# Second norm of a transformer block: half of the second gate tile is multiplied right behind the last transposes

**Trace summary.** How to read it: one execution, slowest core, us unless ns; L and a number is a source line. 1 busy time by engine, 2 the same in 40 slices (tenths; PEclk the granted TensorE clock), 3 DMA queues, 4 the chain that set the end, 5 groups by cost and what they waited for, 6 DMA issues and landing times. The chain is left out here.

```text
span 1919.7 us, 27106 instructions
## 1 busy us (share of the span) xinstructions
PE 1856.3 (97%) x9178; PEld 1558.0 (81%) x9178; DVE 1239.5 (65%) x2309; ACT 831.7 (43%) x1569; POOL 291.0 (15%) x295
## 2 busy tenths in 40 slices
PE   6999999999999998989999999999999999999997
PEld 4888888888888887867787887878888888888886
DVE  5466766556676677764445767699556665566665
ACT  5556556667776667333333221352213322133223
POOL 2311111111111100122310000012111221112211
PEclk9999999999999999989999999999999999999999
DMA  7422222212232211323336543102111211112112
GB/s 242 132 69 76 67 79 69 80 45 79 55 89 77 67 61 45 109 77 111 109 139 201 154 146 112 55 22 66 56 53 44 66 44 60 50 44 66 44 44 99
DMA packets 152158, 158.59 MB, mean 83 GB/s; under 512 B 8084, under 2 KB 131092, under 8 KB 149768
## 3 DMA queue, kind: packets, MB, share of 16 engines
q1 hardware_dynamic: 149848, 156.94, 26.7%
q10 hardware_dynamic: 2224, 0.56, 0.1%
HBM read 121.76 MB, written 28.64 MB: 78 GB/s over the span
## 5 line engine op out<-in xcount | busy, mean ns | idle before, releaser
L210 PE MATMUL ps<-h_hi,w_hi 128*128 128x512 f32 x884 | 359.5, 407 | 6.2 <-DVE h_lo L2336 2.9
L212 PE MATMUL ps<-h_hi,w_lo 128*128 128x512 f32 x884 | 345.8, 391 | 0.0
L211 PE MATMUL ps<-h_lo,w_hi 128*128 128x512 f32 x884 | 345.7, 391 | 0.0
L2305 DVE TENSOR_TENSOR residual<-residual,ps 128x512 f32<-128x512 f32 x240 | 162.9, 685 | 122.2 <-PE ps L212 114.1
L210 PEld LDWEIGHTS ps<-h_hi,w_hi 128*128 128x128 f32 x884 | 166.9, 189 | 39.4 <-DVE h_lo L2336 3.6
L212 PEld LDWEIGHTS ps<-h_hi,w_lo 128*128 128x128 f32 x884 | 166.3, 188 | 36.7
L211 PEld LDWEIGHTS ps<-h_lo,w_hi 128*128 128x128 f32 x884 | 166.9, 189 | 29.1
L788 POOL TENSOR_TENSOR w_lo<-w_raw,w_hi 128x256 fp32r<-128x256 f32 x138 | 102.0, 770 | 549.8 <-ACT w_hi L815 515.2
L2206 ACT ACTIVATE w_hi<-bias 128x512 fp32r<-128x512 f32 x60 | 38.0, 633 | 311.9 <-POOL bias L2089 244.5
L2089 POOL TENSOR_TENSOR bias<-w_raw 128x512 f32<-128x512 f32 x20 | 28.1, 1406 | 729.8 <-PE ps L212 313.1
L210 PE MATMUL ps<-w_down_hi,act_hi 128*128 128x512 f32 x352 | 137.0, 389 | 0.3 <-issue 0.3
(11 more groups left out here) (331 smaller groups left out, 4246.8 us busy)
## 6 DMA issues: line engine op xcount, KB each, us to landing
w_raw<-in_w_in SPq DMA_DIRECT2D x60, 512.0 KB, 5.4
w_raw<-in_w_gate_up SPq DMA_DIRECT2D x44, 512.0 KB, 3.7
k_stack<-k_stack SPq DMA_DIRECT2D x24, 512.0 KB, 5.5
gates_scratch<-gate_sigmoid SPq DMA_DIRECT2D x24, 512.0 KB, 3.6
gate_in<-gates_scratch SPq DMA_DIRECT2D x24, 512.0 KB, 3.7
w_down_raw<-in_w_down SPq DMA_DIRECT2D x11, 1024.0 KB, 4.9
x_all<-in_x SPq DMA_DIRECT2D x8, 512.0 KB, 8.2
bias<-bias_a_scratch SPq DMA_DIRECT2D x4, 1024.0 KB, 5.9
```

What stands on the lines that cost most here:

```text
L210: nc.tensor.matmul(out, w_hi, x_hi, start=first, stop=False)
L211: nc.tensor.matmul(out, w_hi, x_lo, start=False, stop=False)
L212: return nc.tensor.matmul(out, w_lo, x_hi, start=False, stop=last)
L2305: nc.vector.tensor_tensor(res[:, t, cols], res[:, t, cols], src, ALU.add).then_inc(added, 1)
```

**Timings so far.**

| what | value |
|---|---|
| median of 3 runs | 1926.64 us (1923.76 to 1928.05) |
| the profiled execution, its own time | 1921.45 us |
| its span in the trace | 1919.7 us |
| TensorE matmul (PE) busy | 1856.3 us, 97% |
| VectorE (DVE) busy | 1239.5 us, 65% |
| ScalarE (ACT) busy | 831.7 us, 43% |
| GpSimd (POOL) busy | 291.0 us, 15% |
| mean granted TensorE clock | 0.993 of full speed |

**Computes.**

```python
x = x + merged @ w_out[l]
h = _rmsnorm(x, norm_ffn_g[l])
gt, up = jnp.split(h @ w_gate_up[l], 2, axis=-1)     # 1024 x (2 * 2816)
x = x + (jax.nn.silu(gt) * up) @ w_down[l]
return _rmsnorm(x, final_norm_g)
```

**Patch.** The high and low parts of G1 get a place of their own: the third quarter of `act_hi` and `act_lo`, which held weights of the output projection before and holds block sum t3 afterwards. So G1 waits for the last output of the output projection and no longer for G0's products. Its split on ScalarE moves ahead of the second half's square root, and its split on VectorE behind the second half's scaling. TensorE multiplies G1 for half 0 directly behind the second half's transposes, and the rest follows in the old order: G0 and U0 for half 1, G1 for half 1, U1. The first `silu` moves ahead of `h_high(1)`. VectorE starts the sums of t3 only when both halves of G1 are done, since t3's place is then free.

```diff
--- before.py
+++ after.py
@@ -1952,6 +1952,8 @@
 
         w_hi = {kind: gu_hi[:, kind % 2, :] for kind in (G0, U0, G1, U1)}
         w_lo = {kind: gu_lo[:, kind % 2, :] for kind in (G0, U0, G1, U1)}
+
+        w_hi[G1], w_lo[G1] = act_hi[:, 2, :], act_lo[:, 2, :]
         FIRST = [(G0, 0), (U0, 0), (G1, 0), (U1, 0)]
         SLABS_OUT = 2 * OUT_GROUPS
         FIRST_SLABS = [(kind, i, SLABS_OUT + n, (SLABS_OUT + n) % 2, (SLABS_OUT + n) // 2) for n, (kind, i) in enumerate(FIRST)]
@@ -2112,8 +2114,10 @@
 
         def slot_free(eng, kind):
 
-            if kind in (G1, U1):
-                eng.wait_ge(gate_ready if kind == G1 else up_ready, 2)
+            if kind == G1:
+                eng.wait_ge(down_ready, OUTS * OUT_GROUPS)
+            if kind == U1:
+                eng.wait_ge(up_ready, 2)
 
         @block.scalar
         def _(act):
@@ -2123,11 +2127,12 @@
                 slot_free(act, kind)
                 nc.scalar.activation(w_hi[kind], w_raw[:, raw, :], ACT.Copy).then_inc(w_hi_done, 1)
 
-            def silu_part(i, j):
-                for half in range(2):
-                    n = 4 * i + (2 * j + half)
-                    act.wait_ge(gate_ready, n + 1)
-                    if not isinstance(i, int) or i or j:
+            def silu_part(j, halves=(0, 1)):
+
+                for half in halves:
+                    n = 2 * j + half
+                    act.wait_ge(gate_ready, 2 * half + j + 1)
+                    if j:
                         act.wait_ge(hid_done, n - 1)
                     nc.scalar.activation(silu[:, half, :], bank(ps, half), ACT.Silu).then_inc(silu_done, 1)
 
@@ -2180,7 +2185,9 @@
             take_squares(range(4, 6), 0)
             h_high(0)
             take_squares(range(6, 8), 0)
+            split_hi(FIRST_SLABS[2])
             take_root(1, 0)
+            silu_part(0, [0])
             h_high(1)
             def t_hi(block, whole, sums_done, at):
                 for part in range(T_PARTS):
@@ -2233,12 +2240,11 @@
                 act.wait_ge(hid_done, n + 2)
                 nc.scalar.activation(act_hi[:, j, HALF:T], up_sum, ACT.Copy).then_inc(hid_hi, 1)
 
-            silu_part(0, 0)
-            split_hi(FIRST_SLABS[2])
+            silu_part(0, [1])
             t_hi(t1, t1_sum, t_sums, T1_AT)
             hid_part(0, 0, 0)
             split_hi(FIRST_SLABS[3])
-            silu_part(0, 1)
+            silu_part(1)
             t_hi(t2, t2_sum, t_sums, T2_AT)
             d_hi(0)
             t_hi(t3, t3_sum, t_sums, T3_AT)
@@ -2385,6 +2391,7 @@
             add_group(group, [15])
             stats(1, 0)
             scale(1, range(4))
+            split_lo(FIRST_SLABS[2])
             h_low(1, range(KT))
             def combine(parts, part, base, whole, steps=None):
 
@@ -2470,12 +2477,12 @@
             sum_t3 = lambda part: combine([(1, h22[0]), (0, h12[0]), (1, h22[1]), (0, h12[1])], part, T2_AT[1] + 3 * part, t3_sum)
             sum_t1(0)
             sum_t1(1)
-            split_lo(FIRST_SLABS[2])
             dve.wait_ge(t_sums, T1_AT[1])
             sum_t2(0)
             hid_part(0, 0, 0)
             split_lo(FIRST_SLABS[3])
             sum_t2(1)
+            dve.wait_ge(gate_ready, 4)
             sum_t3(0)
             sum_t3(1)
             for part in range(T_PARTS):
@@ -2665,10 +2672,11 @@
             up(FIRST_SLABS[0], 0, gate_ready, [0])
             up(FIRST_SLABS[1], 2, up_ready, [0])
             turn(1, range(KT))
+            up(FIRST_SLABS[2], 0, gate_ready, [0])
             pe.wait_ge(h2_lo, 2 * KT)
             up(FIRST_SLABS[0], 0, gate_ready, [1])
             up(FIRST_SLABS[1], 2, up_ready, [1])
-            up(FIRST_SLABS[2], 0, gate_ready)
+            up(FIRST_SLABS[2], 0, gate_ready, [1])
             up(FIRST_SLABS[3], 2, up_ready)
 
             def pair_body(i, last):
```

**Predicted.** The prediction took TensorE to bound this stretch, with VectorE late at GATE_A. It summed 1926.6 + 2.6 (later GATE_A) + 2.5 (clock) = 1931.7 us and predicted 1931.5 us, 80% range 1927 to 1934.

**After the run.** Change in run time: +0.17%.

| | median | runs |
|---|---|---|
| kernel before | 1925.81 us | 20 |
| changed kernel | 1929.62 us | 20 |
| ratio, after to before | 1.0017, 95% interval 1.001 to 1.0025 | |

The change makes the kernel a little slower: by about 3.3 us (0.0017 of 1925.8), with an interval of 1.9 to 4.8 us. The two medians lie 3.8 us apart, within that interval. The profiled execution after took 1929.81 us.

The account below looks back on a forecast made before the run.

Parts of the forecast that it names:

- The gap behind the transposes is filled: Between the last transposes and the next product, G1's early half fills TensorE's 1.98 us gap, with no matmul added or removed.
- VectorE late at GATE_A: At GATE_A, VectorE's split of its weights ends at 1288.6; GATE_A starts 2.6 us later, after 4.5 us of idle TensorE.
- The clock falls: Behind the 4.5 us idle gap at GATE_A, slow matmuls cost about 2.5 us; a little likelier than not.
- a clock that stays up: Over the new gap at GATE_A the clock keeps its upper level, leaving only the 2.6 us: 1929.2 us.
- the naive reading: Were VectorE in time at GATE_A after all, the filled gap behind the transposes would give 1924.7 us.

**Why the kernel became slower, and what the prediction had right and wrong.**

**The main cause.** The new half slab stands ahead of U0's second half in TensorE's order, so U0's product comes 5.5 us of matmuls later, less the 2 us gap that is filled. VectorE's list is fixed in order, and an early item in it is the product with U0's second half: it idles 3.80 us there, where it had been busy, and everything behind that moves back, down to the split of the weights for GATE_A, the first product of the next tile. TensorE, which has saved 2 us, waits 4.46 us for that split. GATE_A starts 2.38 us later than before. A second price is the clock: in the trace of the changed kernel GATE_A's matmuls, behind that idle time, took 4.39 us and not 2.72. With VectorE's idle time filled with work that it does later anyhow, and nothing else changed, GATE_A started 0.3 us earlier than before, and the ratio to the kernel before went from 1.0017 to 0.9993 (interval 0.9981 to 1.0004): the whole loss was gone.

**The gap behind the transposes is filled: right.** The 1.98 us wait is gone from the trace, and no matmul was added. The prediction held that this gain is more than lost again.

**VectorE late at GATE_A: right, in size too.** Forecast were a start 2.6 us later after 4.5 us of idle TensorE, from three durations of the kernel before (U0's product at its new place, 2.3 us to U1's split, 18.3 us of VectorE's list). Measured were 2.38 and 4.46 us, and the two stretches of VectorE's list took 2.3 and 18.3 us in the changed kernel too.

**The new place of G1 was left out.** The prediction reckoned only with the order of TensorE's products. That VectorE may start t3's sums only when G1 is done is a second bound, which lay close behind: G1 ended about 0.45 us before VectorE came to these sums (ScalarE's `silu` of G1's second half starts at 1277.52, the sums at 1277.97). With G1 in another quarter, where the first of these sums needs no wait, GATE_A started at the same 52.94 us, so it did not bind. With the new place but the old order it did: VectorE waited 4.92 us for G1, and the ratio was 1.0044.

**The clock falls: right, but its full price went into the sum.** After the wait of 4.46 us the granted clock was 0.68 from 1292 to 1294 us, and the last of GATE_A's matmuls were fast again; with G1 in another quarter, behind the same wait, it shows 0.50 from 1290 to 1292 us, the lower of the two levels of 1.2 and 2.4 GHz. With matmuls that nobody reads in the gap it stayed at 1.00 in the one trace taken, and GATE_A took 2.86 us, not 4.39: the idle time is the cause. The Trainium skill's "TensorE: Matmul & The Clock Gate", in Part 1 on the clock gate, says that the default state is throttled and activity releases it, and that the number of slow matmuls differs between runs of the same kernel. The traces agree as far as they go: two kernels with the same work at this place took 4.39 and 5.29 us for GATE_A behind the same wait of 4.46 us, the second with G1 in another quarter.

The forecast held a fall to be only a little likelier than not, but added the whole price of one, 2.5 us, read from a stretch behind 8 us of idle time. That is the step that failed, and with it the forecast sum: 2.6 + 2.5 = 5.1 us, where the runs show 3.3 us (1.9 to 4.8). One fall cost 1.67 us in the changed kernel's trace and 2.57 us within GATE_A with G1 in another quarter. If GATE_A's 2.38 us hold in every run, some 0.9 us are left for the clock on average (3.3 less 2.4; an estimate), less than either trace shows. In how many of the 20 runs the clock fell there is not known. The forecast's other case, a clock that stays up, gave 1929.2 us; the median of 1929.62 us lies next to it, but that does not show that the clock stayed up, for in the profiled run, at 1929.81 us, it fell. The forecast also started from 1926.6 us, the median of three runs, where 20 runs gave 1925.81. So the time lies inside the forecast range with GATE_A's delay foreseen in size, and the clock's share of the time not.

**What the naive reading would have had.** That filling the gap gives 2 us at the end did not come true with any of the orders of VectorE that were tried. With VectorE's idle time used and half of the low parts put off behind GATE_A, GATE_A started 2.2 us earlier than in the kernel before, without a wait. The trace still ended 1.1 us later than that of the kernel before, both counted from the first product of G0, and the ratio was 0.9995 (0.9984 to 1.0007). TensorE waited 2.29 us at UP_B, the sixth product of the same tile, for VectorE's sums: the put-off work had made VectorE's list up to these sums 3.4 us longer, and in the kernel before they are ready just as TensorE comes to UP_B. How much a shorter list of VectorE up to GATE_A and UP_B would give was not tried.

**What to carry to other kernels.**

Before work is moved into a gap of the bound engine, follow what it pushes back: a product that another engine waits for, in a list with fixed order, can cost more than the gap was worth, and the bill comes at the next place where the bound engine needs that list. Such a place shows in the trace of before as a split or sum that ends just ahead of its use (here 0.6 us ahead of it at GATE_A, and just in time at UP_B). The mend that worked here is to put into the other engine's new idle time what it would do later anyhow. Putting work off moved the wait to a later product.

**What the runs showed of the hardware that was not expected.**

Behind gaps of about 2 us the clock fell in some traces and not in others. After a wait of 1.98 us that follows 32 transposes the granted clock stayed at 1.00 in the kernel before; with G1's new place but TensorE's old order the same wait left it at 0.50, with 7 slow matmuls. At UP_B it fell behind a wait of 2.28 us when the lows of t1 and t2 were put behind GATE_A (0.66 from 1327 to 1332 us), and stayed at 1.00 behind 2.29 us when only those of t2 were. Where it fell, gap and slow matmuls together cost 1.7 to 1.8 times the gap: 7 matmuls took 3.13 us at the one place and 9 took 3.64 us at the other, against 0.227 us each at full clock.

VectorE's low parts took longer beside GpSimd's work. With only t2's lows put behind GATE_A, VectorE has these two pairs of 128x1024, the low parts of t2 and of t3:

```profile
1294.06 3.46 DVE L2412 TENSOR_TENSOR merged_half<-merged,merged_half 128x1024 fp32r<-128x1024 f32 x2
...
1298.63 2.35 DVE L2412 TENSOR_TENSOR act_lo<-act_lo_sum,act_hi 128x1024 fp32r<-128x1024 f32 x2
```

and GpSimd this operation beside the first pair and none beside the second:

```profile
1294.27 2.17 POOL L2100 TENSOR_TENSOR w_raw<-w_raw,bias 128x512 f32<-128x512 f32 x1
```

In the kernel before the pair for t3 stands beside that operation of GpSimd, and takes the longer time:

```profile
1292.44 3.46 DVE L2403 TENSOR_TENSOR act_lo<-act_lo_sum,act_hi 128x1024 fp32r<-128x1024 f32 x2
...
1292.64 2.17 POOL L2098 TENSOR_TENSOR w_raw<-w_raw,bias 128x512 f32<-128x512 f32 x1
```

So the same pair took 3.46 us beside GpSimd and 2.35 us without it, and t2's lows took 3.46 us in their new place. That GpSimd is the cause is read from the coincidence; no run changed GpSimd's work alone. Ahead of GATE_A, where GpSimd is idle, all four parts of t1's and t2's lows took 4.62 us in the kernel before, 2.3 us for two: work that is put off can cost more in its new place.
